# Row maxima spread by a repeated column, and softmax weight sums on VectorE instead of GpSimd, in a hybrid decoder step

## The chip, the cores and the metric

The kernel runs on all 8 cores of one Trainium2 chip. The metric is the time on the device in microseconds of the slowest core; a smaller time is better. Each core computes its own 128 positions of the prompt (with two more ahead of them for the convolution) and one of the eight sample sequences. The cores exchange nothing.

## The reference

One inference step of a decoder of two layers, of width 1024, on a prompt of 1024 positions and on eight sequences of one new token each. Layer 0 mixes by forgetting attention with 16 heads of 64, layer 1 by a gated convolution of width 3, and each has a SwiGLU part of width 2816. Everything is float32. The change lies in the attention:

```python
s = einsum('bqhd,bkhd->bhqk', q, k) * HEAD_DIM ** -0.5
s = s + cum_q - cum_k            # sums of the logs of the forget gates
s = where(k_pos <= q_pos, s, NEG_INF)
p = softmax(s)                   # over the keys
o = einsum('bhqk,bkhd->bqhd', p, v)
```

For the sample, the keys and values come from 16 pages of 128 positions out of a paged cache, through a page table.

## The kernel before

**The split of the work.** Each core computes the keys and values of all 1024 positions itself, and the attention of its own 130 queries. The heads go in pairs: PAIRS is 8, and a pair fills 128 partitions. The loop over p from 1 to 7 is the attention part; in this text "stage p" is one turn of it. In stage p, PE computes the scores of pair p-1 in three batches of key blocks, the products of the keys of pair p+1 (eight key tiles of nine matmuls, in halves of higher and lower parts), four blocks of values, and at the end the outputs of pair p-2. After the loop a tail finishes the last two pairs beside the output projection (project). Then come SwiGLU, convolution and SwiGLU, where the weights stream in by SP's queue.

**The scores.** A block of scores has the keys on the partitions and the queries on the columns, so a softmax over keys goes across partitions. DVE's scores_in (L1080) takes the scores out of PSUM and adds gates and mask. maxima (L1091) takes the maximum over the 8 key blocks, which leaves 260 columns of 128 partial maxima. PE turns them (maxima_turned, L484), DVE reduces each turned row to one number (L1104, into mcol, one column for each of three groups), and the numbers must come back as a row that all partitions see. For that DVE multiplies the unit matrix by each of the three columns (L1106, diag), and PE multiplies ones by these diagonals (maxima_spread, L492). DVE's shift (L1109) subtracts the result, ACT takes the exponential (weights_of, L842). The same trick spreads the sample's queries, eight columns of fs, over all partitions in stage 1 (L1161 on DVE, L595 on PE), from where ACT copies them to q_bc.

**The weight sums.** The denominators are the sums of the weights over the keys. weight_sums (L1347, on POOL) adds the 8 key blocks in three steps, of 1040, 520 and 260 columns, into psum_t, and signals p_sum. PE's outputs (L502) runs the 16 products of weights and values, waits for p_sum (L515), and sums psum_t over the partitions by two matmuls with ones. DVE's outputs (L1115) takes the reciprocal and normalises. The last pair's sums are on DVE already (L1227 to L1231).

**The order of the work** is written out by hand; each engine runs its list in order, and semaphores connect them.
- PE, stage p: scores batch 0, maxima_spread(p-2), sample_values in odd stages from 3, value block, scores batch 1, value block, scores batch 2, four key tiles, maxima_turned(p-1), four key tiles, outputs(p-2), two value blocks. The second of these goes to bank 7 and waits for o_up, which DVE's outputs(p-2) signals (L444). In stage 4 the maxima of the sample's scores (z) are turned and spread in between.
- DVE, stage p: scores_in 0, shift(p-2), scores_in 1 and 2, maxima(p-1), maxima_turned(p-1), sample_row in stages 3 and 5 (L990), keys(p+1) (L972: it takes the keys from PSUM, and waits for the last key tile), sample_key, outputs(p-2), and pages (L1129), the reductions of the cache pages that POOL has multiplied. In stage 2 six pages of stage 1 are reduced between the score batches.
- POOL, stage p: weight_sums(p-2), page gathers (indirect DMA), multiplications of pages (L1340 by q_bc, L1344 by z), and low (L1318), which computes the lower halves of the next weights. For values, low waits until DVE's sample_row has read the raw weights. A gather into one of six page buffers waits until DVE has reduced the page that was there.
- ACT: the exponentials, the copies of the values out of PSUM, and the higher halves of the weights. SP: the loads of the weights and constants.

## Time and profile before

| | |
|---|---|
| median of 3 runs | 677.33 us (676.31 to 679.55) |
| the profiled execution, slowest core (core 1) | span 677.5 us |
| spans of the other cores in it | 651.8 to 670.7 us |
| granted TensorE clock, mean, core 1 | 0.950 |
| busy on core 1 | PE 610.5 us, DVE 325.4 us, ACT 95.7 us, POOL 184.2 us |
| stage 1 | 105.6 to 134.3 us |
| stages 2 to 6, by DVE's first scores_in | 134.3, 179.5, 209.2, 252.5, 285.8 us |
| stage 7 and the tail | 315.9 to 363 us |

The span goes from the first to the last instruction of a core. The profile has only the span of its execution; the time of the device beside it is not listed on its own. The profile is of core 1 unless another is named. PE stands for TensorE, DVE for VectorE, ACT for ScalarE, POOL for GpSimd and SP for SyncE. In a row, L1106 is line 1106 of the kernel; the helpers times (L920), plus (L923), reduce (L929), fused (L932) and mm (L393) stand for all that call them, so go by the tile names. In a timeline a row gives the start in us, the duration in us, engine, line, operation, what is written and read, and how many instructions were merged; in brackets stand the idle time of the engine before it and who ended it. A tile's rows give the shortest, median and longest duration in ns. In windows, PEclk is the granted clock as a share of 2.4 GHz.

### The profile page before, as it was taken

How to read it: one execution, taken by the hardware profiler on the slowest of the kernel's cores; microseconds unless marked ns; L12 is line 12 of the kernel's file. 1: busy time of each engine (PE TensorE's matmuls, PEld its weight loads, DVE VectorE, ACT ScalarE, POOL GpSimd, SP SyncE). 2: the span in 40 equal slices, each digit the busy share in tenths (PEclk: the TensorE clock that was granted, in tenths of full speed). 3: DMA queues.
4: the chain of work that ended last, by engine and by line, in shares of the span. 5: the costliest groups of instructions: out<-in, count | busy, mean ns of one | idle time of the engine just before them, and what ended most of it. 6: DMA issues, size and time to landing. Idle time of an engine off the chain costs nothing.

```text
span 677.5 us, 12658 instructions; the slowest of 8 cores (651.8 to 677.5 us)
## 1 busy us (share of the span) xinstructions
PE 610.5 (90%) x5023; PEld 592.7 (87%) x5023; DVE 325.4 (48%) x529; ACT 95.7 (14%) x146; POOL 184.2 (27%) x121
## 2 busy tenths in 40 slices
PE   2986998695897989899989999999999999999995
PEld 2885998594896879799978999999999999999995
DVE  3685156999887787978665110101242321010103
ACT  4540221011212012012012100000100010000002
POOL 0067035859378586770220000000000000000000
PEclk9986998789799798989889999999999999999999
DMA  7891079034505242341299998888868868888300
GB/s 183 224 147 51 1 200 302 10 89 130 160 1 171 91 141 83 101 130 67 60 325 338 342 316 299 294 291 295 309 232 285 297 247 301 289 293 307 115 1 33
DMA packets 30137, 127.85 MB, mean 189 GB/s; under 512 B 5120, under 2 KB 12416, under 8 KB 18176
## 3 DMA queue, kind: packets, MB, share of 16 engines
q1 hardware_dynamic: 22368, 108.47, 49.7%
q0 software_dynamic: 5120, 16.91, 8.5%
q10 hardware_dynamic: 2592, 1.66, 0.8%
q8 instruction: 42, 0.69, 0.4%
q14 instruction: 15, 0.12, 0.1%
HBM read 125.41 MB, written 1.62 MB: 188 GB/s over the span
## 4 chain that ended last, share of the span: by engine, by line
PE 70%; DVE 16%; issue 7%; DMA 4%; ACT 1%; another core or an unknown queue 1%; DVEq 1%; SPq 0%; ACTq 0%
PE PS L393 69%; DVE scores_sb L932 3%; DMA proj_raw_sb<-w_all 2%; DVE q_bc_sb L923 2%; DVE diag_sb L1106 2%; DMA x_f_sb<-xt 2%; DVE z_sb L929 1%; DVE scores_sb L926 1%; DVE smax_sb L929 1%; DVE rden_sb L1119 1%; DVE h_lo_sb L932 1%; DVE x_res_sb L923 1%; DVE k_t_sb L920 1%; PE PS L489 0%
## 5 line engine op out<-in xcount | busy, mean ns | idle before, releaser
L393 PE MATMUL PS<-h_f_sb,w_raw_sb 128*128 128x131 f32 (+1 forms) x1312 | 151.6, 276 | 1.8 <-DVE h_f_sb L920 1.8
L393 PEld LDWEIGHTS PS<-h_f_sb,w_raw_sb 128*128 128x128 f32 x1312 | 148.7, 191 | 3.2 <-issue 2.8
L920 DVE TENSOR_TENSOR gu_sb<-PS,rb_sb 128x524 f32<-128x524 f32 (+1 forms) x22 | 15.4, 700 | 171.8 <-PE PS L393 171.8
L393 PE MATMUL PS<-v_hi_sb,h_hi_sb 128*128 128x256 f32 (+1 forms) x256 | 80.1, 313 | 13.0 <-DVE qo_sb L920 11.7
L393 PE MATMUL PS<-proj_lo_sb,h_hi_sb 128*128 128x256 f32 (+1 forms) x256 | 78.3, 306 | 3.1 <-issue 3.1
L393 PE MATMUL PS<-v_hi_sb,h_lo_sb 128*128 128x256 f32 (+1 forms) x256 | 78.0, 305 | 1.8 <-issue 1.7
L393 PE MATMUL PS<-act_f_sb,w_raw_sb 128*128 128x129 f32 (+1 forms) x640 | 74.4, 275 | 0.0
L393 PEld LDWEIGHTS PS<-act_f_sb,w_raw_sb 128*128 128x128 f32 x640 | 72.9, 191 | 0.0
L393 PEld LDWEIGHTS PS<-v_hi_sb,h_hi_sb 128*128 128x128 f32 x256 | 54.0, 211 | 17.2 <-issue 16.5
L393 PE MATMUL PS<-h_hi_sb,k_hi_sb 128*128 128x342 f32 x192 | 46.2, 349 | 15.4 <-DVE h_lo_sb L932 12.6
L393 PEld LDWEIGHTS PS<-v_hi_sb,h_lo_sb 128*128 128x128 f32 x256 | 53.9, 210 | 2.7 <-issue 2.7
L393 PEld LDWEIGHTS PS<-proj_lo_sb,h_hi_sb 128*128 128x128 f32 x256 | 53.9, 210 | 2.5 <-issue 2.4
L393 PE MATMUL PS<-h_f_sb,proj_raw_sb 128*128 128x131 f32 (+1 forms) x480 | 55.1, 275 | 0.0
L393 PEld LDWEIGHTS PS<-h_f_sb,proj_raw_sb 128*128 128x128 f32 x480 | 54.3, 191 | 0.0
L393 PEld LDWEIGHTS PS<-h_hi_sb,k_hi_sb 128*128 128x128 f32 x192 | 33.5, 202 | 17.8 <-issue 16.9
L393 PE MATMUL PS<-h_lo_sb,k_hi_sb 128*128 128x342 f32 x192 | 44.3, 340 | 0.0
L393 PE MATMUL PS<-h_hi_sb,proj_lo_sb 128*128 128x342 f32 x192 | 44.3, 340 | 0.0
L932 DVE SCALAR_TENSOR_TENSOR scores_sb<-PS,ncum_sb,mask_t_sb 128x130 f32<-128x130 f32 x128 | 35.4, 344 | 17.3 <-PE PS L393 11.3
L1106 DVE TENSOR_SCALAR diag_sb<-sq_c_sb,mcol_sb 128x128 f32<-128x128 f32 x24 | 41.4, 1779 | 1.2 <-DVE mcol_sb L929 0.5
L1340 POOL TENSOR_TENSOR pages_t_sb<-pages_t_sb,q_bc_sb 128x1024 f32<-128x1024 f32 x16 | 37.5, 2383 | 2.0 <-ACT q_bc_sb L750 2.0
L890 ACT ACTIVATE sg_sb<-gu_sb 128x262 f32<-128x262 f32 (+1 forms) x22 | 9.2, 420 | 196.0 <-DVE gu_sb L920 196.0
L393 PEld LDWEIGHTS PS<-h_hi_sb,proj_lo_sb 128*128 128x128 f32 x192 | 35.8, 208 | 0.0
(157 smaller groups left out, 765.0 us busy)
## 6 DMA issues: line engine op xcount, KB each, us to landing
w_raw_sb<-w_all SPq DMA_DIRECT2D x62, 1024.0 KB, 6.6
proj_raw_sb<-w_all SPq DMA_DIRECT2D x35, 1024.0 KB
x_f_sb<-xt SPq DMA_DIRECT2D x7, 513.0 KB, 8.0
proj_raw_sb<-w_all SPq DMA_DIRECT2D x2, 512.0 KB, 5.4
x_res_sb<-xt SPq DMA_DIRECT2D x1, 528.0 KB
mask_t_sb<-mask SPq DMA_DIRECT2D x1, 520.0 KB
k<-k_t_sb ACTq DMA_DIRECT2D x8, 65.0 KB
y<-y_f_sb ACTq DMA_DIRECT2D x2, 258.0 KB, 2.1
```

Of the source, the lines that this page charges most:

```text
L393: return pe.matmul(out, lhs, rhs, start=start, stop=stop, skip_group_check=True)
L890: act.activation(sg[:, g % 2, :, c], gu[:, g % 2, :, 0, c], ACT.Silu).then_inc(silu_up, 1)
L920: return dve.tensor_tensor(out, a, b, ALU.mult)
L923: return dve.tensor_tensor(out, a, b, ALU.add)
L926: return dve.tensor_tensor(out, a, b, ALU.subtract)
L929: return dve.tensor_reduce(out, in_, axis=X_AXIS, op=op)
L932: return dve.scalar_tensor_tensor(out=out, in0=in0, scalar=scalar, in1=in1, op0=op0, op1=op1)
L1106: ins = dve.tensor_scalar(diag[:, c, :], ident, mcol[:, c:c + 1], None, ALU.mult)
L1119: then(dve.reciprocal(rden[:, :], bank(7, NQ, 2 * NQ)))
L1340: ins = gp.tensor_tensor(page, page, q_bc[:, :], ALU.mult)
```

## The change

- PE's maxima_spread no longer multiplies ones by diagonals; its stationary operand is the column mcol, repeated 128 times, and the unit matrix is the moving one. For the third group the last four columns of the unit matrix are taken. The same goes for the sample's queries, whose column of fs is repeated. The tile diag, L1106, L1161 and the semaphore qd_up are gone, and DVE's first maxima_turned no longer waits for qbc_mm.
- weight_sums moves from POOL to DVE, for all pairs, with the same three additions. In the stages it stands between sample_key(p+1) and outputs(p-2). In the tail weight_sums(6) stands ahead of outputs(6), after the last shift, and weight_sums(7) where the written out sums of the last pair were.

```diff
@@ -200,7 +200,6 @@
         h_sample = sb("h_sample", [P, KT], F32, one)
         smax = sb("smax", [P, 2 * NQ], F32, one)
         mcol = sb("mcol", [P, 3], F32, one)
-        diag = sb("diag", [P, 3, P], F32, one)
         z = sb("z", [P, NPG, H], F32, one)
         zbias = sb("zbias", [P, NPG, H], F32, one)
         zpad = sb("zpad", [P, P], F32, one)
...
@@ -491,13 +490,13 @@
 
                 def maxima_spread(p):
 
-                    pe.wait_ge(diag_up, p + 1)
+                    pe.wait_ge(mcol_up, p + 1)
                     if p == 3:
                         pe.wait_ge(l_up, 1)
                     rest = 2 * NQ - 2 * P
-                    mm(bank(6, 0, P), ones, diag[:, 0, :])
-                    mm(bank(6, P, 2 * P), ones, diag[:, 1, :])
-                    mm(bank(6, 2 * P, 2 * NQ), ones, diag[:, 2, P - rest:P]).then_inc(m_mm, 1)
+                    for c, width in enumerate((P, P, rest)):
+                        ins = mm(bank(6, c * P, c * P + width), mcol[:, c:c + 1].broadcast_to([P, P]), ident[:, P - width:P])
+                    ins.then_inc(m_mm, 1)
 
                 def outputs(p, values_done):
 
...
@@ -588,11 +587,11 @@
                         for g, b in blocks[t:t + 1] if t < 2 else ():
                             values(g, b, p - 2)
                         if p == 1:
-                            pe.wait_ge(q_up, PAIRS)
+                            pe.wait_ge(qs_up, 1)
                             keys_tiles(p + 1, 2 * t, 2 * t + 1)
                             for c in QUERIES_AT[t]:
-                                pe.wait_ge(qd_up, c + 1)
-                                mm(bank(3 if c < 4 else 7, (c % 4) * P, (c % 4 + 1) * P), ones, diag[:, c % 3, :]).then_inc(qbc_mm, 1)
+                                mm(bank(3 if c < 4 else 7, (c % 4) * P, (c % 4 + 1) * P),
+                                   fs[:, QS, c:c + 1].broadcast_to([P, P]), ident).then_inc(qbc_mm, 1)
                             keys_tiles(p + 1, 2 * t + 1, 2 * t + 2)
                         if p == 4 and t == 2:
                             pe.wait_ge(z_max, 1)
...
@@ -1096,15 +1092,9 @@
 
                 def maxima_turned(p):
                     dve.wait_ge(t_mm, p + 1)
-                    if p == 0:
-                        dve.wait_ge(qbc_mm, PAIRS)
                     if p > 0:
                         dve.wait_ge(m_mm, p)
-                        dve.wait_ge(diag_up, p)
-                    then(reduce(mcol[:, :], bank(6, 0, 3 * P).rearrange("p (c k) -> p c k", k=P), ALU.max))
-                    for c in range(3):
-                        ins = dve.tensor_scalar(diag[:, c, :], ident, mcol[:, c:c + 1], None, ALU.mult)
-                    ins.then_inc(diag_up, 1)
+                    reduce(mcol[:, :], bank(6, 0, 3 * P).rearrange("p (c k) -> p c k", k=P), ALU.max).then_inc(mcol_up, 1)
 
                 def shift(p):
                     dve.wait_ge(m_mm, p + 1)
...
@@ -1118,6 +1108,16 @@
                         dve.wait_ge(o_up, p)
                     then(dve.reciprocal(rden[:, :], bank(7, NQ, 2 * NQ)))
                     times(qo[:, p, 0:NQ], bank(7, 0, NQ), rden[:, :]).then_inc(o_up, 1)
+
+                def weight_sums(p):
+
+                    dve.wait_ge(p_exp, 2 * p + 2)
+                    if p > 0:
+                        dve.wait_ge(e_mm, p)
+                    s = scores[:, p % 2, :, :, :]
+                    then(plus(psum_t[:, :, :, :], s[:, :, 0:4, :], s[:, :, 4:8, :]))
+                    then(plus(psum_t[:, :, 0:2, :], psum_t[:, :, 0:2, :], psum_t[:, :, 2:4, :]))
+                    plus(psum_t[:, :, 0, :], psum_t[:, :, 0, :], psum_t[:, :, 1, :]).then_inc(p_sum, 1)
 
                 def halves(row, src):
 
...
@@ -1154,11 +1154,6 @@
 
                 for p in range(1, PAIRS):
                     for t in range(len(BATCHES)):
-                        if p == 1:
-                            for c in QUERIES_AT[t]:
-                                if c >= 3:
-                                    dve.wait_ge(qbc_mm, c - 2)
-                                dve.tensor_scalar(diag[:, c % 3, :], ident, fs[:, QS, c:c + 1], None, ALU.mult).then_inc(qd_up, 1)
                         if p == 1 and t == 1:
                             sample_row(1)
                         scores_in(p - 1, t)
...
@@ -1208,6 +1203,7 @@
                         keys(p + 1)
                         sample_key(p + 1)
                     if p >= 2:
+                        weight_sums(p - 2)
                         outputs(p - 2)
                     if p > 1:
                         pages(PAGES_AT.get(p, ())[:3 if p == 3 else None])
...
@@ -1222,13 +1218,9 @@
                 maxima(last)
                 maxima_turned(last)
                 shift(last)
+                weight_sums(last - 1)
                 outputs(last - 1)
-
-                dve.wait_ge(p_exp, 2 * PAIRS)
-                weights = scores[:, last % 2, :, :, :]
-                then(plus(psum_t[:, :, :, :], weights[:, :, 0:4, :], weights[:, :, 4:8, :]))
-                then(plus(psum_t[:, :, 0:2, :], psum_t[:, :, 0:2, :], psum_t[:, :, 2:4, :]))
-                plus(psum_t[:, :, 0, :], psum_t[:, :, 0, :], psum_t[:, :, 1, :]).then_inc(p_sum, 1)
+                weight_sums(last)
                 outputs(last)
 
                 def residual(n, sem_, value):
...
@@ -1344,18 +1336,6 @@
                             ins = gp.tensor_tensor(page, page, z[:, n - NPG, :].unsqueeze(2).broadcast_to([P, H, DH]), ALU.mult)
                         ins.then_inc(page_mul, 1)
 
-                def weight_sums(p):
-
-                    gp.wait_ge(p_exp, 2 * p + 2)
-                    if p > 0:
-                        gp.wait_ge(e_mm, p)
-                    s = scores[:, p % 2, :, :, :]
-                    gp.tensor_tensor(psum_t[:, :, :, :], s[:, :, 0:4, :], s[:, :, 4:8, :], ALU.add).then_inc(p_half, 1)
-                    gp.wait_ge(p_half, p + 1)
-                    gp.tensor_tensor(psum_t[:, :, 0:2, :], psum_t[:, :, 0:2, :], psum_t[:, :, 2:4, :], ALU.add).then_inc(po, 1)
-                    gp.wait_ge(po, p + 1)
-                    gp.tensor_tensor(psum_t[:, :, 0, :], psum_t[:, :, 0, :], psum_t[:, :, 1, :], ALU.add).then_inc(p_sum, 1)
-
                 def low_parts(p):
                     if p in SPLIT_AT:
                         for half in range(2):
...
@@ -1369,8 +1349,6 @@
                 for g in range(NPG):
                     gather(lfp[:, g, :], cache_logf, g, lfp_in)
                 for p in range(PAIRS + 1):
-                    if p >= 2:
-                        weight_sums(p - 2)
                     gather_pages(GATHER_EARLY_AT.get(p, ()))
                     ns = list(PAGES_AT.get(p, ()))
                     first = LOW_AFTER.get(p, 4)
```

## Rows read from the trace of the kernel before

**Rows 1.** The page's busy times, us (share of the span) and instructions

```profile
PE 610.5 (90%) x5023; PEld 592.7 (87%) x5023; DVE 325.4 (48%) x529; ACT 95.7 (14%) x146; POOL 184.2 (27%) x121
```

**Rows 2.** Windows of core 1: stretch, its length, busy us of each engine, PEclk

```profile
363.00:677.50 314.50, 304.73 (x2707) 302.85 (x2705) 60.17 (x145) 23.04 (x43) 0.00 (x0) 1.00 0.74 255
...
133.00:139.00 6.00, 5.92 (x28) 5.95 (x29) 5.90 (x11) 1.75 (x2) 2.17 (x1) 0.51 0.05 14
...
172.00:176.40 4.40, 4.36 (x20) 4.39 (x21) 4.40 (x5) 0.00 (x0) 1.85 (x2) 0.50 0.30 99
...
254.30:258.00 3.70, 3.70 (x24) 3.48 (x25) 3.70 (x9) 2.51 (x3) 0.21 (x1) 0.59 0.91 345
...
289.00:292.40 3.40, 3.40 (x18) 3.40 (x18) 2.32 (x7) 2.20 (x3) 1.28 (x1) 0.51 0.99 254
```

**Rows 3.** Timeline of PE, the instructions behind its long waits

```profile
124.58 0.30 PE L489 MATMUL PS<-sq_c_sb,smax_sb 128*128 128x128 f32 x1 [1.83 <-DVE smax_sb L929]
...
133.08 0.55 PE L393 MATMUL PS<-diag_sb,sq_c_sb 128*128 128x128 f32 x1 [4.17 <-DVE diag_sb L1106]
...
172.04 0.55 PE L393 MATMUL PS<-v_hi_sb,h_hi_sb 128*128 128x256 f32 x1 [10.85 <-DVE qo_sb L920]
...
220.33 0.38 PE L393 MATMUL PS<-qo_sb,k_t_sb 64*128 64x130 f32 x2 [3.72 <-DVE scores_sb L932]
...
254.28 0.38 PE L393 MATMUL PS<-qo_sb,k_t_sb 64*128 64x130 f32 x2 [3.34 <-DVE scores_sb L932]
...
287.61 0.38 PE L393 MATMUL PS<-qo_sb,k_t_sb 64*128 64x130 f32 x2 [2.63 <-DVE scores_sb L932]
```

**Rows 4.** Groups by line: count, busy us, mean ns, idle before

```profile
L1106 DVE TENSOR_SCALAR diag_sb<-sq_c_sb,mcol_sb 128x128 f32<-128x128 f32 x24 | 41.4, 1779 | 1.2 <-DVE mcol_sb L929 0.5
...
L1344 POOL TENSOR_TENSOR pages_t_sb<-pages_t_sb,z_sb 128x1024 f32<-128x1024 f32 x16 | 30.9, 1965 | 8.0 <-ACT z_sb L861 8.0
```

**Rows 5.** The tile diag

```profile
L393 PEld LDWEIGHTS PS<-diag_sb,sq_c_sb x66: 181/192/337, 106.6 to 354.1; 128*128 128x128 f32 x64, 16*128 16x128 f32 x2
...
L1106 DVE TENSOR_SCALAR diag_sb<-sq_c_sb,mcol_sb x24: 274/726/16418, 125.9 to 351.7; 128x128 f32<-128x128 f32 x24
```

**Rows 6.** Timeline of DVE and POOL in stage 2

```profile
152.37 16.81 DVE L1106 TENSOR_SCALAR diag_sb<-sq_c_sb,mcol_sb 128x128 f32<-128x128 f32 x3
...
152.40 11.71 POOL L1340 TENSOR_TENSOR pages_t_sb<-pages_t_sb,q_bc_sb 128x1024 f32<-128x1024 f32 x5
...
164.08 4.63 POOL L1318 TENSOR_TENSOR proj_lo_sb<-proj_raw_sb,k_hi_sb 128x1024 fp32r<-128x1024 f32 x2
```

**Rows 7.** Timeline of DVE and POOL at the end of stage 5

```profile
275.58 2.39 POOL L1318 TENSOR_TENSOR proj_lo_sb<-proj_raw_sb,v_hi_sb 128x1024 fp32r<-128x1024 f32 x1
...
276.00 3.06 DVE L923 TENSOR_TENSOR q_bc_sb<-q_bc_sb,pages_t_sb 128x1024 f32<-128x1024 f32 x1
...
277.93 2.88 POOL L1344 TENSOR_TENSOR pages_t_sb<-pages_t_sb,z_sb 128x1024 f32<-128x1024 f32 x1
```

**Rows 8.** Timeline of DVE on core 5, stage 4

```profile
201.15 3.00 DVE L923 TENSOR_TENSOR z_sb<-z_sb,zbias_sb 128x256 f32<-128x256 f32 x1
```

**Rows 9.** The tile psum_t, the weight sums

```profile
L1353 POOL TENSOR_TENSOR psum_t_sb<-scores_sb x7: 2392/2421/2435, 139.5 to 345.7; 128x1040 f32<-128x1040 f32 x7
...
L1355 POOL TENSOR_TENSOR psum_t_sb<-psum_t_sb x7: 1279/1308/1318, 142.1 to 348.2; 128x520 f32<-128x520 f32 x7
...
L1357 POOL TENSOR_TENSOR psum_t_sb<-psum_t_sb x7: 644/648/655, 143.6 to 349.7; 128x260 f32<-128x260 f32 x7
...
L923 DVE TENSOR_TENSOR psum_t_sb<-scores_sb x1: 1243/1243/1243, 358.1 to 358.1; 128x1040 f32<-128x1040 f32 x1
...
L923 DVE TENSOR_TENSOR psum_t_sb<-psum_t_sb x2: 431/567/703, 359.5 to 360.3; 128x520 f32<-128x520 f32 x1, 128x260 f32<-128x260 f32 x1
```

**Rows 10.** Timeline at the end of stage 2, PE and DVE

```profile
155.94 2.00 PE L393 MATMUL PS<-scores_sb,v_t_sb 128*64 128x130 f32 x32
...
169.10 1.21 DVE L920 TENSOR_TENSOR k_t_sb<-PS,rb_sb 128x1026 f32<-128x1026 f32 x1
```

More of the change, by code:

```diff
@@ L287, in build_program @@
         v_stored = [sem(f"v_stored{i}") for i in range(2)]
-        q_mm, q_up, qs_up, qd_up, qbc_mm, qbc_up = sems("q_mm q_up qs_up qd_up qbc_mm qbc_up")
-        s_mm, s_up, smax_up, t_mm, diag_up, m_mm, shifted = sems("s_mm s_up smax_up t_mm diag_up m_mm shifted")
-        p_exp, p_half, p_sum, e_mm, o_up = sems("p_exp p_half p_sum e_mm o_up")
+        q_mm, q_up, qs_up, qbc_mm, qbc_up = sems("q_mm q_up qs_up qbc_mm qbc_up")
+        s_mm, s_up, smax_up, t_mm, mcol_up, m_mm, shifted = sems("s_mm s_up smax_up t_mm mcol_up m_mm shifted")
+        p_exp, p_sum, e_mm, o_up = sems("p_exp p_sum e_mm o_up")
         page_in = [sem(f"page_in{s}") for s in range(PRING)]
@@ L300, in build_program @@
         y_up, stored = sems("y_up stored")
-        dv, po = sems("dv po")
+        dv = sem("dv")
         groups = [range(0, 3), range(3, 6), range(6, 8)]
@@ L932, in fused @@
                     return dve.scalar_tensor_tensor(out=out, in0=in0, scalar=scalar, in1=in1, op0=op0, op1=op1)
-                ident = sq_c[:, IDENT, :]
                 def first_low(n):
```

## The prediction

> **What bounds the kernel now.** First the page's busy shares [rows 1]: PE is busy for 90% of the span, so nearly everything that makes PE wait is in the time; DVE and POOL, busy for much less, count only through the waits that they cause. Then the windows: after 363 us PE is busy for 305 of 314 us [rows 2] (the feed-forward and convolution layers); the change does not touch that part, so it is a constant behind the attention stages (the loop over p, 105 to 363 us). There PE is idle in a few long waits, which the timeline of PE shows in brackets [rows 3]: 4.17 us for the diagonals, 10.85 us for DVE's outputs(0), 3.72 us in the middle of stage 4, 3.34 and 2.63 us at the ends of stages 4 and 5. The other seven cores show nearly the same list. Behind each long wait PE runs on at its lower level for a while: granted clock 0.51 in the 6 us after the first, 0.50 in the 4.4 us after the second, 0.59 and 0.51 after the last two [rows 2], which is 1.2 instead of 2.4 GHz for most of the stretch. Half of such a stretch is lost: 2.9, 2.2, 1.5 and 1.7 us, so I put 2.2 us on a new wait of some 2 us or more.
>
> Why is DVE late? The 24 diagonals take 1779 ns on average [rows 4], though the quickest of them takes 0.27 us [rows 5]. The timeline of both engines shows it [rows 6]: three of them last 16.81 us, from 152.37, exactly while POOL multiplies five pages (11.71) and splits two weight halves (4.63). The first of them alone took 16.42 us (the longest [rows 5]): it stood behind all seven. In the other stages each waits out one POOL instruction. The total is 41.4 us against some 5.5 without POOL.
>
> Additions on DVE with both inputs in SBUF meet the same [rows 7]: the one asked for at 276.00 takes 3.06 us, ends 1.1 us after the POOL operation that was running, and POOL's next one takes 2.88 instead of some 1.9 [rows 4, 7]. On core 5 an addition of 256 columns takes 3.00 beside a weight sum on POOL [rows 8]. Operations with an input in PSUM or one input are not stretched: k_t, from PSUM, takes 1.21 us at any time [rows 10].
>
> **Part 1: no diagonals.** DVE is rid of 24+8 instructions. On PE the same 32 matmuls stay, fp32 and of the same size; only the repeated column is now the stationary operand. No row shows a repeated column being loaded; the bounds are nothing, and double the load of diag_sb, 0.19 us by its row [rows 5], for 64 loads, 12 us. I take nothing, as that row is of the same shape and type. Stage 1: DVE reaches its maxima some 1.5 us earlier, PE's wait of 1.83 at 124.58 nearly goes with its slow stretch (-1.5, -2.0), and the wait of 4.17 with its own (-4.2, -2.9). That is 10.6 us. In stage 2 DVE then has less lead: between the score batches it reduces six pages, and PE waits about 1.0 and 1.1 us at the third batch and at the turning of the maxima. Left over at the last key tile of stage 2: **8.0 us earlier**.
>
> **Part 2: the weight sums move to DVE.** The seven sums on POOL took 2.42+1.31+0.65 us each [rows 9], and nobody waited for them. On DVE one takes 1.24+0.70+0.43 [rows 9], 2.6 us with its waits. The place is what counts. At a stage's end PE finishes the key tiles, runs 2.0 us of output products [rows 10], then waits for p_sum. DVE can start only when the key tiles are done, and runs in order: keys (1.21 [rows 10]), sample_key (0.15), then the sums. Even undisturbed they are ready 1.5+2.6+0.2 = 4.3 us after the key tiles, so PE waits **2.3 us**, in every stage from 2 to 6, where before it waited for nothing. Behind that wait lie outputs(p-2), the page reductions and the next scores_in on DVE's queue, and on PE's the value blocks.
>
> Now POOL. The sums read two SBUF operands, so each of the three can meet a POOL operation, and POOL gets its next one in between.
> - Stage 2: the page chain starts when DVE has reduced the fifth page, 4 us before the key tiles end, and lasts 16.3 us [rows 6]. All three sums lie in it: 1.5 + 1.6 (wait) + 1.24 + 2.35 + 0.70 + 2.35 + 0.43 = 10.2 us, a PE wait of 8.0.
> - Stages 3 and 5: POOL's two low parts are released by the end of sample_row, 2 us before the key tiles end, and a page multiply follows. 1.5 + 1.45 + 1.24 + 2.35 + 0.70 + 0.43 = 7.7, or 7.3 with the shorter multiply: PE waits of 5.4 and 5.0.
> - Stage 4: six multiplies and two low parts, running past the sums: 1.5 + 0.7 + 1.24 + 1.90 + 0.70 + 2.35 + 0.43 = 8.8, a wait of 6.8.
> - Stage 6: POOL has finished its pages early, as its sums are gone. 2.3.
>
> Here the Trainium skill (SBUF — State Buffer, "Who interferes with whom") speaks against this change: a Vector instruction with two SBUF inputs contends with a GpSimd one that reads SBUF, and the second to issue blocks until the first has finished. By the page each sum waits for one operation, which is the sum above; by the first diagonal in the chain's row [rows 6] it could wait for the whole chain. The rows on additions [rows 7] show one each and are nearest in kind, so I take one.
>
> **The ledger against the profiled span** (minus is earlier):
> - up to stage 2's last key tile: -8.0
> - end of stage 2: the wait of 10.85 and 2.2 behind it go, 8.0 and 2.2 come: -2.9
> - end of stage 3: 5.4+2.2 come, 0.85 go: +6.8
> - middle of stage 4: the 3.72 and a 1.09 behind it, with 3.1 of slow clock, go for the most part. DVE's addition to z no longer meets a POOL sum (3.00 on core 5 [rows 8]), and the page gathers have moved off this place, where ACT and DVE stood still with no releaser in the profile. About 2.1 of waits for the z chain remain: -5.8
> - end of stage 4: 6.8+2.2 come; 3.34+1.5 go, as PE is now the later one: +4.2
> - end of stage 5: 5.0+2.2 come, 2.63+1.7 go: +2.9
> - end of stage 6: 2.3+2.0: +4.3
> - stage 7: outputs(5) waits 2.3 for its sum, and scores_in behind it is late: +3.3
> - tail: weight_sums(6) now stands ahead of outputs(6) after the last shift, so outputs(6) waits 3 us on PE and the last sums end 2.6 us later; 0.7 of diagonals saved, and a project hidden in it: +2.0
>
> Sum: -16.7 + 23.5 = **+6.8 us**. The page's execution has a span of 677.5 us, the median of the runs is 677.33, so both are one base: 684.3, say **684 us**. Of the 36 us of stretch in the diagonals only two waits of PE, 15 us together, stood on its path; paid for are waits of PE in seven places.
>
> **Rivals.**
> 1. *The sums slip in between POOL's operations*, or POOL is elsewhere by then. For it: POOL is 30 us lighter and its chains could end before the sums. Against it: the stretched additions [rows 7, 8], and the chains are released by DVE's and ACT's own steps in the same stage. All waits are 2.3 then: 5.7, 3.1, 4.5 and 2.7 less, so 16 us less: 668. This is the case on the other side; it decides once the sums of two of stages 2 to 5 are free. Chance 0.25.
> 2. *About no change.* Waits of 2.3 us don't pull the clock down, or half the meetings occur: 4 to 8 us less than forecast: 678. Against it: the waits of 1.83 and 2.63 have slow stretches behind them. Chance 0.15.
> 3. *Starvation, as of the diagonal behind seven operations* [rows 6], now of a sum: stage 2's chain runs out first (+5.0), stage 4's too (+2.5): 691. For it: one such row on every core; against it: that was a tensor_scalar. Chance 0.10.
> 4. *The change doesn't do what it says*: the repeated column loads at double price, 32 matmuls, up to 12 us on PE, 696. No row speaks for it. It is in the forecast's upper tail.
>
> The forecast holds 0.50, with 680.8 to 690 as its own range. About 0.5%, or 3.4 us, is what a measurement of this kernel can tell from no change. Faster: rival 1, 0.25. Same: rival 2, 0.15. Slower: forecast and rival 3, 0.60. The range takes in rivals 1 and 3 without the last tenth on either side: 667 to 693.
>
> **What would show it.** Right: PE waits for DVE's psum_t in each stage from 2 to 6, over 5 us in stages 2 to 5; the psum_t additions on DVE average well over 0.8 us; POOL multiplies of 2.9 to 3.6 us among those of 1.9 to 2.4; no 4.17 or 10.85 us wait; q_bc adds and k_t unchanged. Wrong: sums of 2.4 us in every stage (rival 1), a granted clock of 1.00 right behind the new waits (rival 2), a sum of over 8 us (rival 3), loads of mcol_sb and fs_sb above 0.19 us (rival 4).

## The result and the profile after

The changed kernel takes 694.63 us (median of 4 runs, 694.09 to 695.82), the kernel before 678.44 us beside it (median of 4 runs). The ratio is 1.0266, 95% interval 1.0239 to 1.0292: slower by some 2.7%. In some executions some of the cores show a lower granted clock and the time is longer (694.72 us in one of the four of the kernel before): the ratios leave such executions out, the medians do not, and where a profile below has such cores its mean leaves them out. The forecast was 684.0 with a range of 667 to 693. The direction was right; the loss is more than twice what the ledger gave, and the time lies 1.6 us above the range.

The profiled execution has a span of 694.1 us on its slowest core, which is core 7 here. To see where the time went, both attention parts are cut at the same instructions: the first turning of the maxima, then the start of each matmul on psum_t (the moment at which the denominators of a stage are there), up to the first matmul of the feed-forward layers. The windows of the kernel before, core 1 (start and end, length, busy us of PE, PEld, DVE, ACT and POOL with their instructions, granted clock, DMA share, GB/s):

```profile
124.60:157.80 33.20, 29.04 (x207) 27.58 (x209) 32.04 (x33) 4.78 (x6) 25.10 (x16) 0.85 0.30 82
157.80:200.80 43.00, 32.15 (x259) 30.67 (x257) 37.47 (x41) 6.14 (x9) 29.45 (x17) 0.88 0.33 88
200.80:239.20 38.40, 32.73 (x254) 30.80 (x252) 30.30 (x48) 5.99 (x9) 26.46 (x18) 0.91 0.38 116
239.20:274.10 34.90, 31.56 (x257) 30.09 (x255) 29.67 (x42) 6.20 (x9) 25.64 (x16) 0.95 0.33 108
274.10:307.50 33.40, 30.77 (x251) 29.41 (x249) 27.58 (x34) 3.93 (x6) 26.25 (x16) 0.95 0.39 121
307.50:335.70 28.20, 27.71 (x253) 26.67 (x251) 20.54 (x43) 5.09 (x9) 4.35 (x3) 0.94 0.12 41
335.70:365.40 29.70, 26.07 (x255) 24.17 (x250) 21.73 (x39) 4.82 (x5) 4.33 (x3) 0.94 0.98 323
sum 240.80, PE 210.03 PEld 199.40 DVE 199.33 ACT 36.95 POOL 141.58; mean PE 30.00 PEld 28.49 DVE 28.48 ACT 5.28 POOL 20.23
```

The same windows of the changed kernel, core 7:

```profile
124.80:165.50 40.70, 25.16 (x207) 23.62 (x208) 34.16 (x34) 4.99 (x6) 34.73 (x19) 0.90 0.29 94
165.50:203.50 38.00, 32.57 (x255) 30.96 (x255) 27.80 (x41) 5.83 (x8) 22.29 (x12) 0.90 0.23 72
203.50:244.20 40.70, 32.84 (x252) 30.57 (x252) 28.30 (x42) 6.35 (x9) 20.24 (x14) 0.92 0.41 134
244.20:281.70 37.50, 32.51 (x255) 30.90 (x255) 28.37 (x42) 5.83 (x8) 23.81 (x14) 0.91 0.23 73
281.70:316.30 34.60, 31.64 (x247) 30.02 (x248) 22.29 (x32) 3.94 (x6) 13.40 (x10) 0.92 0.44 143
316.30:346.90 30.60, 27.98 (x249) 26.72 (x250) 22.54 (x43) 5.11 (x9) 0.00 (x0) 0.94 0.10 30
346.90:382.10 35.20, 29.26 (x251) 27.21 (x252) 23.12 (x37) 4.81 (x5) 0.00 (x0) 0.85 0.82 297
sum 257.30, PE 211.96 PEld 200.01 DVE 186.57 ACT 36.86 POOL 114.47; mean PE 30.28 PEld 28.57 DVE 26.65 ACT 5.27 POOL 16.35
```

Read the two sums first. The attention part grew from 240.8 to 257.3 us, by 16.5. PE was busy for 1.9 us more (212.0 against 210.0) and idle for 14.6 us more (45.3 against 30.8). DVE and POOL did less: 12.8 and 27.1 us of busy time are gone. Two engines were relieved and the third waits longer. Behind it, the feed-forward and convolution layers take 312 us in both.

Whom PE waited for is in its timeline, at the matmuls on psum_t in stages 2 to 7 and for weight_sums(6) in the tail; this answers to [rows 3]:

```profile
165.46 0.70 PE L392 MATMUL PS<-psum_t_sb,sq_c_sb 128*64 128x130 f32 x4 [13.29 <-DVE psum_t_sb L922]
203.49 0.70 PE L392 MATMUL PS<-psum_t_sb,sq_c_sb 128*64 128x130 f32 x4 [5.43 <-DVE psum_t_sb L922]
244.17 0.70 PE L392 MATMUL PS<-psum_t_sb,sq_c_sb 128*64 128x130 f32 x4 [6.34 <-DVE psum_t_sb L922]
281.69 0.70 PE L392 MATMUL PS<-psum_t_sb,sq_c_sb 128*64 128x130 f32 x4 [4.99 <-DVE psum_t_sb L922]
316.25 0.44 PE L392 MATMUL PS<-psum_t_sb,sq_c_sb 128*64 128x130 f32 x4 [2.96 <-DVE psum_t_sb L922]
346.86 0.44 PE L392 MATMUL PS<-psum_t_sb,sq_c_sb 128*64 128x130 f32 x4 [2.15 <-DVE psum_t_sb L922]
371.77 0.44 PE L392 MATMUL PS<-psum_t_sb,sq_c_sb 128*64 128x130 f32 x4 [3.20 <-DVE psum_t_sb L922]
```

Seven waits, 38.4 us together; before, none of these matmuls waited over 0.6 us. Of the waits in [rows 3], the one of 1.83 us has shrunk to 0.6, and those of 4.17, 10.85, 3.72, 3.34 and 2.63 us are gone. Five of the seven are within 0.5 us of the prediction's terms (5.4, 6.8 and 5.0 us for stages 3 to 5, 2.3 in stage 7, 3 in the tail). The sixth, of stage 6, is 2.96 for 2.3. The one of stage 2 is 13.29 where 8.0 was put down. DVE and POOL ahead of it, which answers to [rows 6]:

```profile
148.99 9.29 POOL L1332 TENSOR_TENSOR pages_t_sb<-pages_t_sb,q_bc_sb 128x1024 f32<-128x1024 f32 x4
...
151.89 0.15 DVE L980 COPY fs_sb<-k_t_sb 128x1 f32<-128x1 f32 x1
151.99 11.99 DVE L922 TENSOR_TENSOR psum_t_sb<-scores_sb 128x1040 f32<-128x1040 f32 x1
158.25 4.62 POOL L1310 TENSOR_TENSOR proj_lo_sb<-proj_raw_sb,k_hi_sb 128x1024 fp32r<-128x1024 f32 x2
...
164.08 1.23 DVE L922 TENSOR_TENSOR psum_t_sb<-psum_t_sb 128x520 f32<-128x520 f32 x2
```

The first addition of the sum is asked for at 151.99 and ends at 163.98, 1.1 us after POOL's last instruction (158.25 + 4.62 = 162.87). It stood behind five POOL instructions: of the four multiplications in the first row the one that was running and two more, and both low parts. It is the picture of the diagonal in [rows 6]; the diagonal is gone and the sum has taken its place.

In stages 3 to 5 it is different. POOL's instructions follow one another without a gap there too, but each addition waits for one of them at most. Stage 3 and stage 4, DVE and POOL:

```profile
194.22 4.73 POOL L1310 TENSOR_TENSOR proj_lo_sb<-proj_raw_sb,v_hi_sb 128x1024 fp32r<-128x1024 f32 x2 [10.21 <-DVE v_row_sb L931]
197.94 2.11 DVE L922 TENSOR_TENSOR psum_t_sb<-scores_sb 128x1040 f32<-128x1040 f32 x1
198.91 3.34 POOL L1332 TENSOR_TENSOR pages_t_sb<-pages_t_sb,q_bc_sb 128x1024 f32<-128x1024 f32 x1
...
228.78 12.21 POOL L1336 TENSOR_TENSOR pages_t_sb<-pages_t_sb,z_sb 128x1024 f32<-128x1024 f32 x6 [7.70 <-ACT z_sb L860]
237.72 1.51 DVE L922 TENSOR_TENSOR psum_t_sb<-scores_sb 128x1040 f32<-128x1040 f32 x1
239.34 4.69 DVE L922 TENSOR_TENSOR psum_t_sb<-psum_t_sb 128x520 f32<-128x520 f32 x2
240.95 5.29 POOL L1310 TENSOR_TENSOR proj_lo_sb<-proj_raw_sb,k_hi_sb 128x1024 fp32r<-128x1024 f32 x2
```

In stage 4 POOL runs from 228.78 to 246.24 without a break, eight instructions, and three additions get in one after the other. So the lack of a gap alone does not keep DVE out. All additions of the changed kernel by shape (shortest, median, longest), and who waited for them:

```profile
L922 DVE TENSOR_TENSOR psum_t_sb<-psum_t_sb x16: 429/700/2650, 164.1 to 376.1; 128x520 f32<-128x520 f32 x8, 128x260 f32<-128x260 f32 x8
L922 DVE TENSOR_TENSOR psum_t_sb<-scores_sb x8: 1235/1378/11990, 152.0 to 374.0; 128x1040 f32<-128x1040 f32 x8
...
  PE PS L392: 38.4, 7
```

The repeated column is loaded as fast as the diagonal was; this answers to [rows 5]:

```profile
L392 PEld LDWEIGHTS PS<-sq_c_sb,mcol_sb x48: 185/190/190, 127.6 to 366.4; 128*128 128x128 f32 x48
```

And the granted clock in the stretches right behind the waits of stages 2, 3, 4, 6 and 7 (PEclk is the third number from the end):

```profile
165.50:171.00 5.50, 5.50 (x27) 5.16 (x28) 4.63 (x6) 0.00 (x0) 0.94 (x1) 0.50 0.41 95
...
203.50:209.00 5.50, 5.50 (x28) 5.17 (x29) 4.54 (x5) 0.00 (x0) 1.25 (x3) 0.54 0.27 95
...
244.20:250.00 5.80, 5.80 (x30) 5.46 (x31) 4.53 (x6) 0.00 (x0) 3.98 (x3) 0.54 0.03 6
...
316.30:322.00 5.70, 5.70 (x36) 5.53 (x37) 4.82 (x5) 0.48 (x1) 0.00 (x0) 0.70 0.01 3
...
346.90:351.00 4.10, 4.10 (x31) 3.80 (x32) 2.83 (x8) 0.00 (x0) 0.00 (x0) 0.70 1.04 369
```

Behind the long waits PE runs at its lower level nearly throughout (0.50 to 0.54, which is 1.2 GHz with a short piece of 2.4), behind the waits of 2 to 3 us for a little over half of the stretch. What is lost is the length times one minus the share: 2.8, 2.5, 2.7, 1.7 and 1.2 us. The 2.2 of the ledger was a fair mean.

### The profile page after: what moved, and what is told of

The parts are those of the page before. It is cut to its first block, busy times and chain, and to the rows that moved or that the text cites. A ratio compares the mean times of both kernels' runs of the same rounds, so it can differ in the third digit from the quotient of the medians.

```text
span 694.1 us, 12598 instructions; the slowest of 8 cores (672.4 to 694.1 us)
## 1 busy us (share of the span) xinstructions
PE 609.9 (88%) x5023; PEld 591.9 (85%) x5023; DVE 307.9 (44%) x518; ACT 95.7 (14%) x146; POOL 155.0 (22%) x100
## 4 chain that ended last, share of the span: by engine, by line
PE 74%; DVE 15%; issue 5%; DMA 4%; ACT 1%; another core or an unknown queue 1%; DVEq 0%; SPq 0%; ACTq 0%
PE PS L392 73%; DVE psum_t_sb L922 5%; DMA proj_raw_sb<-w_all 2%; DVE smax_sb L928 2%; DVE scores_sb L931 2%; DMA x_f_sb<-xt 2%; DVE k_t_sb L919 1%; DVE scores_sb L925 1%; DVE z_sb L928 1%; DVE h_lo_sb L931 1%; DVE x_res_sb L922 1%; PE PS L488 1%; DVE acc_sb L922 1%; ACT h_hi_sb L790 0%
## 5 line engine op out<-in xcount | busy, mean ns | idle before, releaser
L392 PE MATMUL PS<-h_hi_sb,k_hi_sb 128*128 128x342 f32 x192 | 45.3, 344 | 13.8 <-DVE h_lo_sb L931 11.8
L392 PEld LDWEIGHTS PS<-h_hi_sb,k_hi_sb 128*128 128x128 f32 x192 | 33.2, 200 | 15.9 <-issue 15.0
L392 PE MATMUL PS<-h_lo_sb,k_hi_sb 128*128 128x342 f32 x192 | 42.8, 330 | 0.0
L392 PE MATMUL PS<-h_hi_sb,proj_lo_sb 128*128 128x342 f32 x192 | 42.6, 329 | 0.0
L392 PE MATMUL PS<-psum_t_sb,sq_c_sb 128*64 128x130 f32 x32 | 4.5, 365 | 38.4 <-DVE psum_t_sb L922 38.4
L392 PEld LDWEIGHTS PS<-psum_t_sb,sq_c_sb 128*64 128x64 f32 x32 | 2.2, 170 | 39.9 <-issue 39.9
```

Source lines behind the costliest of these rows:

```text
L392: return pe.matmul(out, lhs, rhs, start=start, stop=stop, skip_group_check=True)
```

## The experiments

Times to the first turning differ by core and by execution, whatever the kernel: 105 to 125 us in the profiles of before and of after, 103 to 128 in those below. So each experiment is read by two numbers: its time, and "the stretch", the mean over the cores of the time from the first turning to the first matmul of the feed-forward layers. The stretch is 236.6 us before (232.6 to 240.8 by core) and 256.2 after (255.0 to 257.3). The waits told here are PE's, and alike on all cores unless the text says otherwise.

### Each half of the change alone

The spread without diagonals, with the sums back on POOL where they were (weight_sums(6) of the tail too; the last pair's stay on DVE):

```diff
 # DVE
                     if p >= 2:
-                        weight_sums(p - 2)
                         outputs(p - 2)
...
 # POOL
                 for p in range(PAIRS + 1):
+                    if p >= 2:
+                        weight_sums(p - 2)
```

> The changed kernel with the weight sums back on POOL, so only the diagonals are gone. Theory (the diagonals' stretch cost two PE waits and their slow stretches, and the loss is all in the place of the sums): PE's waits for psum_t vanish in stages 2 to 6 and 7, the waits of 4.17 and 10.85 us stay away, and the time is 650 to 660 us against some 678 of the kernel before, ratio 0.96 to 0.975. Rival (the repeated column or the fewer instructions themselves cost, or the earlier stages are lost to other waits): 675 us or more.

Measured: 659.81 us (654.57 to 668.54, 5 runs), before 679.19 on that chip; the stretch is 221.2 us, 15.3 less than before. The same kernel once more, beside a later one:

> The kernel of e1_spread_only once more, beside e9_sums_shared on the same chip, for the size of what the spread brings alone: 650 to 660 us, 219 to 224 us from the first turning to the feed-forward layers. If the time to the first turning (102 to 126 us in the profiles so far) is the largest difference between executions, the times of both kernels scatter by it and the stretch behind it does not.

Measured: 661.79 us (654.14 to 676.07, 4 runs), before 677.59; the stretch is 220.3 us. The windows of core 0 in this run, from the first turning to the feed-forward layers, end in

```profile
118.50:145.60 27.10, 24.89 (x205) 23.54 (x207) 21.03 (x31) 4.63 (x6) 25.42 (x16) 1.00 0.28 97
...
sum 222.00, PE 203.85 PEld 193.67 DVE 166.80 ACT 36.84 POOL 142.89; mean PE 29.12 PEld 27.67 DVE 23.83 ACT 5.26 POOL 20.41
```

so PE is idle for 18.2 us where it was idle for 29.4 us on this core before (30.8 on core 1), and up to the sums of stage 2 the clock is at 1.00 throughout. The spread is a gain of some 16 us. The spans of its cores in the profile run from 638 to 653 us, and the stretches only from 219 to 223: most of that difference lies ahead of the first turning (106 to 120 us).

The other half, the diagonals kept and the sums on DVE at the place that the change gives them:

```diff
 # DVE, the kernel before
                         sample_key(p + 1)
                     if p >= 2:
+                        weight_sums(p - 2)
                         outputs(p - 2)
```

> The kernel before with the weight sums on DVE at the place of the change; the diagonals stay. Theory (each sum is a wait of PE of 2.3 us and up, while the diagonals' stretch stays): slower than before by 15 to 30 us, 693 to 708 us; in stage 2 the diagonals wait out POOL's whole chain of some 16 us and the sums behind them meet no POOL operation and take 2.4 us. Rival (the sums cost only together with the earlier DVE of the change): within 5 us of before.

Measured: 709.46 us (median of 4), ratio 1.0463, interval 1.0367 to 1.056; the stretch is 267.7 us, 31 more than before. The time is 1.5 us above the expected range. PE's waits by whom it waited for (total, times, longest):

```profile
PE PS L393 <- DVE psum_t_sb L923: 44.8, 7, 15.2
...
PE PS L393 <- DVE diag_sb L1106: 4.5, 1, 4.5
```

In stage 2 the diagonals still take 16.7 us there; the three additions behind them are not stretched (1.24, 0.70 and 0.43 us), and PE waits 15.2 us all the same, as they come so late. So the expectation for stage 2 was met, and the wait is the diagonal's doing as much as the sum's.

The halves are -15.8 us (mean of both runs of the spread) and +31.1 us. Their sum, +15.3, is 4 us under the +19.6 of both together: with the sums on DVE the spread brings only 11.5 us (267.7 to 256.2). The change is one good half and one bad half of twice its size.

### The sums on DVE, but at another place

weight_sums(p-2) directly behind maxima_turned(p-1), when PE still has its last four key tiles ahead, instead of behind keys(p+1), which waits for those tiles; and weight_sums(6) ahead of the last shift:

```diff
                     maxima_turned(p - 1)
+                    if p >= 2:
+                        weight_sums(p - 2)
...
                     if p >= 2:
-                        weight_sums(p - 2)
                         outputs(p - 2)
...
-                shift(last)
                 weight_sums(last - 1)
+                shift(last)
```

> The changed kernel with weight_sums(p-2) directly behind maxima_turned(p-1), ahead of sample_row and keys, where DVE waits for the key tiles anyway, and weight_sums(6) between maxima_turned(7) and the last shift. Theory (the place costs, not the engine): PE waits for p_sum no more in stages 3 to 6 and in the tail; stage 7's 2.16 us stays; in stage 2 the sum is asked for while the page chain starts, so it may stand behind the whole chain and hold keys(3) up, with a PE wait of 8 to 13 us left there. 660 to 672 us, ratio 0.97 to 0.99. Rival (DVE's time itself is the bound, so that the sums cost wherever they stand): over 685 us.

Measured: 666.94 us (666.37 to 669.60, 5 runs), ratio 0.9846, interval 0.9773 to 0.9919; the stretch is 232.1 us, 24 less than that of the changed kernel, with the same instructions on the same engines. PE's waits for sums in stages 3 to 7 and in the tail are all under 1 us, in stage 7 too, where 2.16 was expected to stay. What the place still costs is seen elsewhere: at the end of stage 4 PE waits 4.6 us for scores, where it was 3.3 before and nothing in the changed kernel. The wait for the sum of stage 2 stays, 13.3 us, although the sum was asked for 5.6 us earlier (21.6 us behind the first turning instead of 27.2). Core 3, DVE and POOL in stage 2 (the first addition and what ran beside it):

```profile
142.50 17.54 DVE L922 TENSOR_TENSOR psum_t_sb<-scores_sb 128x1040 f32<-128x1040 f32 x1
142.72 11.62 POOL L1333 TENSOR_TENSOR pages_t_sb<-pages_t_sb,q_bc_sb 128x1024 f32<-128x1024 f32 x5
...
154.31 4.62 POOL L1311 TENSOR_TENSOR proj_lo_sb<-proj_raw_sb,k_hi_sb 128x1024 fp32r<-128x1024 f32 x2
```

17.54 us for an addition of 1.24: it began 0.22 us ahead of POOL's chain of seven and ended at 160.04, 1.1 us behind the chain's end at 158.93. Asking earlier brought nothing, as it got in only behind the whole chain.

### Is it the amount of POOL's work, or that it comes without a gap?

The changed kernel, where POOL waits for its own multiplication after each of the five pages of stage 2. This adds no work, only a short gap:

```diff
                         ins.then_inc(page_mul, 1)
+                        if n in PAGES_AT[2]:
+                            gp.wait_ge(page_mul, n + 1)
```

> The changed kernel, where POOL waits for the end of each of its own page multiplies of stage 2 (pages 6 to 10) before it issues the next. Theory (a POOL chain issued without a break keeps the port, a break between two instructions lets the waiting addition in): the first sum of stage 2 takes 1.5 to 3.5 us instead of 11.99, PE's wait there falls from 13.28 to some 8 us, the time falls by 4 to 7 us against the changed kernel, to 688 to 691. Rival (the starving has to do with something else, such as the page gathers in flight): the sum still takes some 12 us and the time stays at 694.

Measured: 688.78 us (685.60 to 689.63, 4 runs), 5.9 less than the changed kernel's 694.63 (measured at another time, with the kernel before at 679.19 instead of 678.44); the stretch is 251.6 us, 4.6 less. The first addition takes 3.4 us instead of 12.0, and PE's wait in stage 2 is 8.6 us. That is the 8.0 of the prediction and 0.6 more: with the gaps each of the three additions waits for one instruction, as the ledger had assumed (3.42, 2.65 and 2.38 us on core 0).

Both at once, the place of the third experiment and the gaps:

> As e3_sums_after_turned, all sums on DVE, and POOL waits for its own multiply after each of the five pages of stage 2. Theory (DVE's addition is kept out as long as POOL issues one instruction directly behind the other): the first addition of stage 2 takes at most 5 us instead of 17.5, PE's wait of 13.3 us goes, and the stretch from the first turning to the feed-forward layers is 216 to 221 us, as in e5. Rival (what DVE waits for is the amount of POOL's work, not that it comes without a gap): the addition still takes over 10 us, and the stretch stays at 230 us or more.

Measured: 660.25 us (658.99 to 662.89, 4 runs), before 677.25; the stretch is 223.8 us (without cores 4 and 5). Core 3:

```profile
146.19 3.72 DVE L922 TENSOR_TENSOR psum_t_sb<-scores_sb 128x1040 f32<-128x1040 f32 x1
146.42 2.39 POOL L1333 TENSOR_TENSOR pages_t_sb<-pages_t_sb,q_bc_sb 128x1024 f32<-128x1024 f32 x1
...
149.07 3.08 POOL L1333 TENSOR_TENSOR pages_t_sb<-pages_t_sb,q_bc_sb 128x1024 f32<-128x1024 f32 x1 [0.26 <-POOL pages_t_sb L1333]
...
155.34 0.70 PE L392 MATMUL PS<-psum_t_sb,sq_c_sb 128*64 128x130 f32 x4 [3.40 <-DVE psum_t_sb L922]
```

POOL's first instruction runs from 146.42 to 148.81. DVE's addition ends at 149.91, 1.1 us after it, and POOL's next one, begun at 149.07, takes 3.08 instead of 2.3 to 2.4. So a gap of 0.26 us is enough for DVE to be served, and then it is POOL that is held. The amount of work is the same as in the row of 17.54 us. The rival falls: in this chain the gap decides. Why the gapless instructions of stages 3 to 5 let additions in, and those of stage 2 don't, no run shows. Neither the operation nor the operands tell them apart: on core 7 of the next experiment an addition of 1040 columns, asked for in stage 3 beside the same multiplications by q_bc, ends after 2.89 us, between two of them. The stretch is 3 us above the expected range, with a wait of 3.4 us left in stage 2.

Or the sum of stage 2 alone back on POOL, the others on DVE as in the third experiment:

```diff
 # DVE
-                    if p >= 2:
+                    if p >= 3:
                         weight_sums(p - 2)
...
 # POOL
                 for p in range(PAIRS + 1):
+                    if p == 2:
+                        weight_sums(0)
```

> As e3_sums_after_turned, but the sum of stage 2 alone is back on POOL, at its old place. In e3 the stretch from the first turning to the feed-forward layers was 231 to 233 us on every core and still held PE's wait of 13.3 us in stage 2, behind an addition of 17.5 us. Theory (place and starvation are all that the sums cost; DVE has room for the others): the wait and its slow stretch go, the stretch is 216 to 220 us, the time some 652 to 658 us, at most 3 us from e1_spread_only (219 to 224 us). Rival (the stage 2 wait only hides a later one, as the three sums of 17 us and outputs(0) fall due together): 224 us or more and a new wait of over 4 us in stage 2 or 3.

Measured: 660.11 us (658.07 to 661.76, 4 runs), ratio 0.9747, interval 0.9690 to 0.9805; the stretch is 221.2 us (without cores 4 and 5). The wait of 13.3 us is gone (10.9 of the stretch), but the stretch is 1 us and the time 2 us above the expected ranges; the stretch is that of the spread alone, so the six sums moved to DVE neither gain nor lose. On four cores (0 to 3) PE now waits 2.7 to 3.5 us for the reduced maxima in stage 3, on two others (6 and 7) 2 us ahead of a value block for DVE's outputs, which is the rival's sort of wait, though a smaller one.

### The tail, and the queries

The changed kernel with the tail's half of the third experiment alone:

```diff
-                shift(last)
                 weight_sums(last - 1)
+                shift(last)
```

> The changed kernel with weight_sums(6) ahead of the last shift instead of behind it; stages 2 to 6 as they are. Theory (the last two stages cost some 4 us of the change's loss, by PE's wait of 3.2 us and what stands behind it): from the first turning to the feed-forward layers 251 to 253 us instead of 255 to 257, and 3 to 5 us less in time. Rival (the place of that sum hides nothing, since the last sum stands behind the same exponentials): within 1 us of the changed kernel, the wait of 3.2 us only moved.

Measured: 691.61 us (690.38 to 696.62, 5 runs), ratio 1.0238, interval 1.0179 to 1.0297; the stretch is 252.3 us, 3.8 less, all of it in the last 35 us. The wait in the tail on core 0:

```profile
366.58 0.44 PE L392 MATMUL PS<-psum_t_sb,sq_c_sb 128*64 128x130 f32 x4 [0.66 <-DVE psum_t_sb L922]
```

3.20 has become 0.66. Ahead of the last shift DVE stands idle for 3.10 us in the changed kernel, as it waits for PE's spread, and the sum of 2.6 us fits in there:

```profile
366.74 2.39 DVE L925 TENSOR_TENSOR scores_sb<-scores_sb,PS 128x1040 f32<-128x1040 f32 x2 [3.10 <-PE PS L392]
```

Last, the spread alone (sums on POOL) with the diagonals of the queries made again in stage 1, those of the maxima not:

```diff
+                                pe.wait_ge(qd_up, c + 1)
                                 mm(bank(3 if c < 4 else 7, (c % 4) * P, (c % 4 + 1) * P),
-                                   fs[:, QS, c:c + 1].broadcast_to([P, P]), ident).then_inc(qbc_mm, 1)
+                                   ones, diag[:, c % 3, :]).then_inc(qbc_mm, 1)
...
+                                dve.tensor_scalar(diag[:, c % 3, :], ident, fs[:, QS, c:c + 1], None, ALU.mult).then_inc(qd_up, 1)
```

> As e1_spread_only (all sums on POOL), but the eight diagonals of the query row are made again in stage 1; those of the maxima are not. Theory (what the spread brings is the three diagonals behind the maxima, in stage 1 and stage 2, the latter 16.8 us of DVE): within 3 us of e1, 650 to 661 us, and the wait of 10.85 us does not come back. Rival (the eight diagonals made DVE late in stage 1, and through it all that follows): over 5 us slower than e1, with PE's wait of 4.2 to 5.7 us in stage 1 back.

Measured: 658.19 us (656.01 to 659.82, 5 runs), before 677.25; the stretch is 219.4 us (without cores 6 and 7), against 221.2 and 220.3 without these eight. The stretch begins behind them, where PE's wait at the first turning is 1.8 us instead of 0.6; in the time this does not show. The gain is in the three diagonals behind each turning.

### A share for each engine

The spread alone, with the sums of stages 3 and 4 on DVE behind the turning and five on POOL:

```diff
 # DVE
                     maxima_turned(p - 1)
+                    if p in (3, 4):
+                        weight_sums(p - 2)
...
 # POOL
-                    if p >= 2:
+                    if p >= 2 and p not in (3, 4):
                         weight_sums(p - 2)
```

> As e1_spread_only, with the sums of stages 3 and 4 on DVE directly behind the turning of the maxima and the other five on POOL. Rows behind it: the stretch of stages 2 to 4 was 93 to 95 us in e5 (these two sums on DVE) and 98 us in e1, the stretch behind it 119 us in e1 and 123 us in e5. Theory (each sum goes to the engine that has room in that stage): both halves add up, 213 to 218 us from the first turning to the feed-forward layers, a time of 648 to 656 us. Rival (a gain in one stage is given back in the next, as PE only meets a later wait on DVE): 219 to 224 us, no different from e1.

Measured: 656.88 us (653.43 to 660.48, 4 runs), ratio 0.9721, interval 0.9586 to 0.9857; the stretch is 218.5 us (217.7 to 220.0 by core). It lies between theory and rival, 2 to 3 us better than the spread alone, and the times overlap. Inconclusive as a gain over the spread alone; it is faster than the kernel before by 2.8%, and so than the changed one too, whose ratio is 1.0266.

## Why the prediction was wrong in size

The ledger, put onto the same cuts (core 1 before, the ledger's terms added, core 7 after):

| part, ending at | before | forecast | after | missed by |
|---|---|---|---|---|
| first turning | 124.6 | 123.1 | 124.8 | +1.7 |
| sums of stage 2 | 33.2 | 34.7 | 40.7 | +6.0 |
| of stage 3 | 43.0 | 36.7 | 38.0 | +1.3 |
| of stage 4 | 38.4 | 41.6 | 40.7 | -0.9 |
| of stage 5 | 34.9 | 37.3 | 37.5 | +0.2 |
| of stage 6 | 33.4 | 33.6 | 34.6 | +1.0 |
| of stage 7 | 28.2 | 32.5 | 30.6 | -1.9 |
| feed-forward layers | 29.7 | 32.7 | 35.2 | +2.5 |

For example, stage 3: 43.0, less the 10.85 and its 2.2 of slow clock and 0.85, plus 2.2 and the 5.4. Together the last seven are 249.1 forecast and 257.3 measured.

**The step that failed** is in Part 2, the weighing for stage 2: whether an addition waits for one POOL operation or for the whole chain. "The rows on additions show one each and are nearest in kind, so I take one" was the wrong choice for this stage; in stages 3 to 5 it held. The diagonal of [rows 6] stood in the same stage beside the very chain that the sum would meet, so it was the nearest row, though the operation was another. The addition of [rows 7] comes from the end of stage 5. It got in after one instruction although POOL's next one stood directly behind it (275.58 + 2.39 = 277.97, the next at 277.93). It was even written two lines above that the page chain lasts through all three sums. Measured: 13.29 us for 8.0. Rival 3 had the mechanism, and for stage 2 its price (+5.0 for +5.3), with a chance of 0.10; its other term, +2.5 in stage 4, did not come: that sum's additions took 1.51, 2.21 and 2.38 us, one instruction each. The fourth experiment shows that 4.7 of the 5.3 us come from the unbroken run of stage 2's chain: with gaps in it the wait is 8.6. Why this chain alone keeps DVE out stays open, so it is in part luck that stages 3 to 5 came out as forecast.

Here the Trainium skill (SBUF — State Buffer, "Who interferes with whom") was cited for the second to issue blocking until the first has finished. The trace agrees that one of the two is held, but not on which or for how long: the addition of 17.54 us began 0.22 us ahead of POOL's chain and still ended behind all seven of its instructions. In stage 3 the trace agrees: the addition that was asked for second gets in after one instruction, and then POOL's multiplication takes 3.34 us instead of 2.3 to 2.4.

The first part of the prediction also says that operations with one input are not stretched. The most stretched of all, the diagonal of 16.42 us [rows 5], multiplies one matrix by one column; only for an input in PSUM and for DVE's reductions of pages (1.21 us beside POOL) do the rows bear it out.

**Part 1, stage 1: right.** The wait of 4.17 us is gone and that of 1.83 down to 0.6, and stage 2 up to the sums would have been 26.7 us by the forecast; the spread alone has 27.1 to 27.2 on all cores. The waits of 1.0 and 1.1 us that should be left are there (1.19 and 1.0).

**Part 1, the price of the repeated column: right.** 190 ns a load, nothing added; rival 4 falls.

**The wait of 10.85 us: right, but only for this kernel.** It is gone. With the sums on POOL part of the gain is lost again: stages 3 and 4 take 69 to 72 us by core, against 78 to 82 before: 10 us less on core 1 and 8 in the mean, where the terms gave 13.

**Stages 3 to 5: right** in the waits (5.43, 6.34 and 4.99 for 5.4, 6.8 and 5.0), and so in their cause: the place alone costs 2.2 to 3 us, as stages 6 and 7 show, and meetings with single POOL instructions the rest. The working is less exact than it looks: the ledger gets from the end of a sum to PE's wait by taking off 2.2 us in stage 2, 2.3 in stages 3 and 5 and 2.0 in stage 4, where the products last 2.0 in its own row. That the place decides is shown by the third experiment: where PE still has work ahead of it, the sums bring no wait of over 1 us in these stages, though the one of stage 4 still meets POOL and takes 6.9 us. In the middle of stage 4 the waits left over come to 1.5 us, for the 2.1 put down.

**Stage 6: mis-sized,** 2.96 for 2.3: nothing of POOL's is in that sum (POOL's last instruction ends at 300.6 us, the wait begins at 313.3), so it is DVE's own queue: its sum begins 1.88 us behind the start of PE's products (I put 1.5) and lasts 2.94 us (I put 2.6), with 0.46 us of idle time ahead of the third addition. **Stage 7 and the tail: together right within 0.6,** but shared out wrongly: 2.15 at stage 7, and 5.5 us more than before behind it, of which 3.8 are the place of weight_sums(6), as the seventh experiment shows.

**Rivals 1 and 2: refuted.** No sum of stages 2 to 5 slips in. Slow stretches follow the waits of 2 us too.

**The base** was a choice with a consequence. Core 1, which the page shows, waited 3.72 us for scores in the middle of stage 4 and 1.1 more behind it; core 3 did the same, and the other six waited 3 to 3.6 us there in all. Stage 4's part was 38.4 us on core 1 and 35 to 36 on those six, and the whole stretch 240.8 where the mean was 236.6. The changed kernel has no such difference: 255.0 to 257.3. So the ledger could book -5.8 for core 1, but on an ordinary core the change costs 19.6 us, not 16.5. Last, +1.7 us come from the part ahead of the first turning, which the change doesn't touch but for its last wait, and whose length differs by 20 us among cores; the slowest core happened to begin late in both executions. That cannot be predicted from one profile, and the range had no term for it.

## What to carry to other kernels

Before moving work to a less busy engine, ask where in that engine's queue it will stand: behind an instruction that waits for PE, 2.6 us of work cost PE 2.2 to 6.3 us of wait and a slow stretch; ahead of it, waits of under 1 us for sums. Where VectorE and GpSimd both read SBUF, look at how long GpSimd's instructions follow each other without a gap, since VectorE may have to wait for that whole run (in stage 2) or for one of them (in stages 3 to 5); the row to go by is one from the same stage with the same neighbour, not one with the same operation. And take a change apart in the forecast: a gain of 16 us and a loss of 31 us in one diff are two results.

## What the runs showed of the hardware that was not expected

- An addition of 1.24 us took 11.99 and 17.54 us beside five and seven GpSimd instructions without a gap, ending 1.1 us after the last of them both times. Gaps of 0.26 us between the same instructions brought it to 3.4 and 3.7 us, and then GpSimd's next one was held (3.08 instead of 2.4).
- A gap is not always needed: in stages 3 to 5 of the changed kernel GpSimd's instructions followed one another without one, and the same addition took 2.11, 1.51 and 2.11 us. What sets the chain of stage 2 apart is not shown.
- Beginning first does not help: the additions of 17.54 and 3.72 us began 0.22 and 0.23 us ahead of GpSimd's instruction and ended behind it.
- The part ahead of the first turning took 103 to 128 us by core and execution, in eleven kernels that differ there only in the queries' diagonals and the waits around them, while the stretch behind it repeated within 1 us for the one kernel that was run again, in the mean over the cores.
